# Output projection of a hybrid decoder layer: the first block's products split in halves, squares and loads put in another order

## The edit

The convolution half of block 0 is squared and summed before the last attention batch, and its products for seven of the eight outputs stand right behind that batch. The last pair of heads is normalized by quarters of the tokens: the first on VectorE, the others on GpSimd; the waits of each block are for its quarters alone. Block 0's attention products then complete the open sums in their banks. The squares and sums of blocks 1 to 4 come earlier in the order, those of blocks 3 and 4 ahead of fold A's and fold B's products or evacuations; block 3 comes before cross-attention's first sum. Fold B's evacuations go 12 to ScalarE and 4 to VectorE, instead of 8 and 8. The load of w_xq waits for the first residual block, and residual blocks 2 to 4 wait for w_xq. The banks' turn is fitted to this. The diff is cut to its core; most removed lines are left out.

```diff
+    sqo_a0 = v3(sb("sqo_a0", 62016, 4 * EBW, BF16), 4)
...
+    bank_turn = S_BANK[1:4] + [O_BANK[2 * (gr % 2) + h] for gr in (N_GR - 2, N_GR - 1) for h in range(2)] + S_BANK[0:1]
+    for key in (("ost", 0, 0), ("ost", 0, 1), ("ost", 1, 0)):
+        bank_no[key] = S_BANK[0]
...
+        bank_no[key] = bank_turn[len(placed) % 8]
...
+    def place_ost(j):
+        for half in range(2):
+            place(("ost", j, half))
...
+    place(("ost", 1, 1))
+    place_ost(2)
...
+    place_ost(3)
...
+    place_ost(4)
+    place_o(3)
...
+    fold_on = ["act" if m % 2 == 0 else "dve" for m in range(16)] + ["dve" if m % 4 == 3 else "act" for m in range(16)]
+    fold_ev = [(on, fold_on[:m + 1].count(on)) for m, on in enumerate(fold_on)]
+    def fold_at(on):
+        return fold_on.count(on)
+    def mixed_at(j):
+        return 1, 12 + min(j, 3)
...
+        def ostat(j, half):
+            pe.wait_ge(s_osq, 2 * j + half + 1)
+            b = bank_no["ost", j, half]
+            sums(b, sqo_a0 if (j, half) == (0, 1) else sqo3[half], 4, EB[j][1], s_ost)
+            free[b] = (s_oln, 2 * j + half + 1)
+        def half_of(j, half, oc, b):
+            e0, n = EB[j]
+            for c in range(4):
+                m = t.matmul(bank(b, n), lhsT=w_out3[:, 4 * (1 - half) + c, oc * 128:(oc + 1) * 128],
+                             rhs=mix3[half][:, c, e0:e0 + n], start=(half, c) == (0, 0), stop=(half, c) == (1, 3))
+            return m
...
+                half_of(j, 0, oc, b)
+                half_of(j, 1, oc, b).then_inc(s_og, 1)
...
+        ostat(0, 0)
+        av(N_BT - 1)
+        pe.wait_ge(s_mx, 1)
+        pe.wait_ge(d_wout, 16)
+        for oc in range(7):
+            half_of(0, 0, oc, take(bank_no["op", 0, oc]))
+            if oc == 3:
+                ostat(0, 1)
+        ostat(1, 0)
+        pe.wait_ge(s_mx, 2)
+        for oc in range(8):
+            b = bank_no["op", 0, oc]
+            if oc == 6:
+                ostat(1, 1)
+            if oc == 7:
+                half_of(0, 0, oc, take(b))
+            half_of(0, 1, oc, b).then_inc(s_og, 1)
+            free[b] = (s_oadd, oc + 1)
...
+            on, at = fold_ev[m]
+            free[b] = (s_fea if on == "act" else s_fed, at)
...
             sums(b, sqf3, 8, n, s_fst)
             free[b] = (s_fln, j + 1)
-        ostat(0)
-        oproj(0)
+        def ostats(j):
+            for half in range(2):
+                ostat(j, half)
+        ostats(2)
         oproj(1)
+        ostats(3)
         fold_A()
         oproj(2)
+        ostats(4)
+        oproj(3)
         xstat(0)
-        oproj(3)
         fold_B()
         oproj(4)
         xstat(1)
-        pe.wait_ge(s_fea, 16)
-        pe.wait_ge(s_fed, 16)
+        pe.wait_ge(s_fea, fold_at("act"))
+        pe.wait_ge(s_fed, fold_at("dve"))
         for j in range(NEB + 1):
             if j < NEB:
                 pe.wait_ge(s_hq, j + 1)
...
+            act.wait_ge(s_acc, hp_grp[hp] - (k == 0))
+            a.activation(out=part, in_=part, func=AF.Ln, bias=vcol(C_TINY)).then_inc(s_aln, 1)
...
+                act.wait_ge(s_acc, hp_grp[hp])
+                a.activation(out=den[:, 0:2], in_=den[:, 0:2], func=AF.Ln, bias=vcol(C_TINY)).then_inc(s_aln0, 1)
+                act.wait_ge(s_aln0, hp + 1)
...
+        def osq(j, half):
+            e0, n = EB[j]
+            m = 2 * j + half
+            if half == 1:
+                act.wait_ge(s_attn3, mixed_at(j)[0])
+                act.wait_ge(s_attn, mixed_at(j)[1])
+            if j >= 1 and m != 3:
+                act.wait_ge(s_ost, m - 1)
+            a.activation(out=sqo3[half][:, :, 0:n], in_=mix3[half][:, :, e0:e0 + n], func=AF.Square).then_inc(s_osq, 1)
+        def ors(j, half):
+            m = 2 * j + half
+            act.wait_ge(s_ost, m + 1)
+            if j >= 1:
+                act.wait_ge(s_ors, m - 1)
+            if j >= 2:
+                act.wait_ge(s_mx, m - 3)
+            rstd(("ost", j, half), EB[j][1], 512.0, lno[half], rso[half][j % 2], s_oln, m + 1, s_ors)
...
+                if n == N_BT - 2:
+                    osq(0, 0)
...
+            for k in range(16):
+                if fold_on[k] != "act":
+                    continue
...
+                a.activation(out=A3[:, k // 2, 512 * (k % 2):512 * (k % 2) + 512], in_=ps(("A", k), 512), func=AF.Copy).then_inc(s_fea, 1)
+                if k == 2:
+                    ors(3, 0)
+                    ors(3, 1)
...
+            for k in range(16):
+                if fold_on[16 + k] != "act":
+                    continue
...
+                a.activation(out=B3[:, k // 2, 512 * (k % 2):512 * (k % 2) + 512], in_=ps(("B", k), 512), func=AF.Copy).then_inc(s_fea, 1)
...
+        act.wait_ge(s_attn, 12)
+        n0 = EB[0][1]
+        a.activation(out=sqo_a0[:, 0:3, 0:n0], in_=attnT3[:, 0:3, 0:n0], func=AF.Square)
+        ors(0, 0)
+        recip_of(3, 0)
+        recip_of(3, 1)
+        recip_of(3, 2)
+        act.wait_ge(s_attn3, 1)
+        a.activation(out=sqo_a0[:, 3, 0:n0], in_=attnT3[:, 3, 0:n0], func=AF.Square).then_inc(s_osq, 1)
+        ors(0, 1)
+        osq(1, 0)
+        osq(1, 1)
+        ors(1, 0)
+        recip_of(3, 3)
+        osq(2, 0)
+        ors(1, 1)
+        osq(2, 1)
+        ors(2, 0)
+        ors(2, 1)
+        osq(3, 0)
+        osq(3, 1)
...
+        osq(4, 0)
+        osq(4, 1)
...
+        ors(4, 0)
+        ors(4, 1)
...
+        def onorm(j, half):
...
+            dve.wait_ge(s_ors, 2 * j + half + 1)
+            if half == 1:
+                dve.wait_ge(s_attn3, mixed_at(j)[0])
+                dve.wait_ge(s_attn, mixed_at(j)[1])
+            part = mix3[half][:, :, e0:e0 + n]
+            scaled(part, part, 4, (C_GCONV, C_GATT)[half], rso[half][j % 2][:, 0:n]).then_inc(s_mx, 1)
+        def oadd(j, ocs=range(8)):
...
+            for oc in ocs:
...
+            dve.wait_ge(s_attn, 15)
+            for k in range(16):
+                if fold_on[k] != "dve":
+                    continue
...
+                v.tensor_copy(out=A3[:, k // 2, 512 * (k % 2):512 * (k % 2) + 512], in_=ps(("A", k), 512)).then_inc(s_fed, 1)
+                if k == 5:
+                    onorm(2, 1)
...
+            for k in range(16):
+                if fold_on[16 + k] != "dve":
+                    continue
...
+                v.tensor_copy(out=B3[:, k // 2, 512 * (k % 2):512 * (k % 2) + 512], in_=ps(("B", k), 512)).then_inc(s_fed, 1)
...
+        onorm(0, 0)
+        dve.wait_ge(s_ard, 13)
+        v.tensor_tensor(out=attnT3[:, 3, 0:2], in0=acc3[1][:, 0, 0:2], in1=acc3[1][:, 1, 0:2], op=ALU.mult)
+        num, rec = by_token(acc3[1], 0)
+        v.tensor_tensor(out=v3(attnT3[:, 3, 2:514], 128), in0=num, in1=rec, op=ALU.mult).then_inc(s_attn3, 1)
+        onorm(0, 1)
+        oadd(0, range(0, 2))
+        onorm(1, 0)
+        oadd(0, range(2, 5))
+        onorm(1, 1)
+        oadd(0, range(5, 8))
+        onorm(2, 0)
...
+        onorm(3, 0)
+        onorm(3, 1)
...
+        oadd(3)
+        onorm(4, 0)
+        onorm(4, 1)
+        evac_B()
...
+        def finish(hp, k):
...
+            pool.wait_ge(s_ard, 4 * hp + k + 1)
+            if k == 0:
+                g.tensor_tensor(out=attnT3[:, hp, 0:2], in0=acc[:, 0, 0:2], in1=acc[:, 1, 0:2], op=ALU.mult)
+            num, rec = by_token(acc, k)
+            g.tensor_tensor(out=v3(attnT3[:, hp, 2 + 512 * k:514 + 512 * k], 128), in0=num, in1=rec, op=ALU.mult).then_inc(s_attn, 1)
+        for hp in range(3):
...
+                finish(hp, k)
...
+        finish(3, 1)
+        finish(3, 2)
...
+        pool.wait_ge(d_xres[0], 16)
...
+        finish(3, 3)
...
+            if j == 2:
+                sp.wait_ge(s_ost, 2)
+                sp.wait_ge(d_wxq, 16)
```

More of the change, by code:

```diff
@@ L193, in build_program @@
     s_attn, s_attn3 = sem("attn_pool"), sem("attn_dve")
+    s_aln0 = sem("aln0_act")
     s_osq, s_ost, s_oln, s_ors, s_mx = sem("osq_act"), sem("ostat_pe"), sem("oln_act"), sem("orstd_act"), sem("mixed_dve")
@@ L351, in build_program @@
     wdn_turn = sorted(range(8), key=lambda pos: (wdn_after[pos], DOWN_ORDER.index(pos)))
+    bank_turn = S_BANK[1:4] + [O_BANK[2 * (gr % 2) + h] for gr in (N_GR - 2, N_GR - 1) for h in range(2)] + S_BANK[0:1]
+    for key in (("ost", 0, 0), ("ost", 0, 1), ("ost", 1, 0)):
+        bank_no[key] = S_BANK[0]
     def place(key):
-        bank_no[key] = len(placed) % 8
+        bank_no[key] = bank_turn[len(placed) % 8]
         placed.append(key)
@@ L360, in place_o @@
     def place_o(j):
-        if j + 1 < NEB:
-            for half in range(2):
-                place(("ost", j + 1, half))
         for oc in range(8):
             place(("op", j, oc))
+    def place_ost(j):
+        for half in range(2):
+            place(("ost", j, half))
     def place_fold(what):
@@ L369, in place_fold @@
             place((what, k))
-    for half in range(2):
-        place(("ost", 0, half))
     place_o(0)
+    place(("ost", 1, 1))
+    place_ost(2)
     place_o(1)
+    place_ost(3)
     place_fold("A")
```

(99 more changed lines are left out.)

## The program it belongs to

```python
q, k, v, gate_b, gate_c, x_in = jnp.split(rms_norm(x, g_mix) @ w_in, ...)
attn = dilated_window_attention(q, k, v, ...)          # three patterns, merged
conv = gate_b * causal_dwconv(gate_c * x_in, w_short_conv)
mixed = concatenate([rms_norm(attn, g_attn_out), rms_norm(conv, g_conv_out)], -1)
x = x + mixed @ w_out                                   # the output projection
x = x + memory_cross_attention(rms_norm(x, g_xattn), ...)
x = x + conv_ffn(rms_norm(x, g_ffn), ...)
return rms_norm(x, g_final)
```

## The kernel as it stood

| | before |
|---|---|
| median of 3 runs | 1175.3 us (1173.88 to 1177.84) |
| profiled execution | 1174.0 us, span of its slowest core 1172.4 us |
| TensorE busy (matmul) | 1076.1 us, 92% of the span |
| VectorE busy | 689.2 us, 59% |
| ScalarE busy | 557.9 us, 48% |
| GpSimd busy | 223.4 us, 19% |

### Profiler output for the unedited kernel

The page is one execution under the profiler, slowest core; times in us unless marked ns, Lnnn a source line. Parts: engine busy times, 40 slices in busy tenths (PEclk is TensorE's granted clock), DMA queues, the critical chain, the costliest instruction groups (busy, mean ns, idle before and its releaser), DMA issues.

```text
span 1172.4 us, 21430 instructions; the slowest of 8 cores (1163.1 to 1172.4 us)
## 1 busy us (share of the span) xinstructions
PE 1076.1 (92%) x7744; PEld 618.0 (53%) x7744; DVE 689.2 (59%) x1146; ACT 557.9 (48%) x843; POOL 223.4 (19%) x217
## 2 busy tenths in 40 slices
PE   3898999999988859899999999999999998899996
PEld 1454566677666536455555544444444444455553
DVE  0553543355888867654565787777777777212324
ACT  2434433334898873526454555555555555112111
POOL 2423111110033300000000133333333333200000
PEclk9998999999988969899999999999999999899999
DMA  9894533227200279403000011122222221902223
GB/s 217 184 229 122 143 72 86 44 91 158 75 3 3 30 140 211 126 1 54 1 1 1 1 30 32 30 37 37 37 37 37 37 37 22 162 15 58 58 58 115
DMA packets 28262, 83.10 MB, mean 71 GB/s; under 512 B 2176, under 2 KB 16640, under 8 KB 25344
## 3 DMA queue, kind: packets, MB, share of 16 engines
q0 software_dynamic: 9744, 35.68, 19.0%
q1 hardware_dynamic: 18416, 46.06, 13.3%
HBM read 104.82 MB, written 12.58 MB: 100 GB/s over the span
## 4 chain that ended last, share of the span: by engine, by line
PE 56%; ACT 14%; issue 10%; DVE 10%; POOL 5%; DMA 4%; ACTq 0%; DVEq 0%; POOLq 0%; SPq 0%
PE psall L429 37%; PE psall L705 13%; POOL act L1316 5%; ACT tv L951 3%; ACT tg L951 3%; PE psall L550 3%; DVE tv L1202 3%; ACT e_sb L824 3%; DVE tg L1198 2%; DMA xs<-xb 2%; PE psall L511 2%; ACT tg L939 2%; DMA w_in<-w_in 1%; DVE hN L987 1%; DVE e_sb L1080 1%
## 5 line engine op out<-in xcount | busy, mean ns | idle before, releaser
L429 PE MATMUL psall<-hf,wup 128*128 128x412 bf16 (+1 forms) x1760 | 323.4, 336 | 12.4 <-DVE tg L1202 2.6
L429 PEld LDWEIGHTS psall<-hf,wup 128*128 128x128 bf16 x1760 | 164.2, 97 | 171.2 <-issue 48.8
L1316 POOL TENSOR_TENSOR act<-tg,tv 128x410 bf16<-128x410 f32 (+1 forms) x110 | 116.0, 1054 | 347.7 <-ACT tg L939 347.7
L429 PE MATMUL psall<-hN,w_in 128*128 128x384 bf16 (+3 forms) x1152 | 170.7, 309 | 0.0
L705 PE MATMUL psall<-act,wdn 128*128 128x410 bf16 (+1 forms) x880 | 160.7, 339 | 6.5 <-POOL act L1316 6.5
L951 ACT ACTIVATE tg<-psall,vecs 128x410 f32<-128x410 f32 (+1 forms) x110 | 76.2, 693 | 150.7 <-POOL act L1316 144.4
L429 PEld LDWEIGHTS psall<-hN,w_in 128*128 128x128 bf16 x1152 | 112.9, 98 | 55.4 <-issue 0.4
L705 PEld LDWEIGHTS psall<-act,wdn 128*128 128x128 bf16 x880 | 86.1, 98 | 75.9 <-issue 8.6
L1198 DVE SCALAR_TENSOR_TENSOR tg<-psall,vecs,tg 128x410 f32<-128x410 f32 (+1 forms) x110 | 70.8, 644 | 79.6 <-ACT tg L951 79.6
L824 ACT ACTIVATE e_sb<-psall 128x1024 bf16<-128x1024 f32 x96 | 94.7, 1022 | 16.1 <-PE psall L511 14.8
L987 DVE SCALAR_TENSOR_TENSOR hN<-xs,vecs,rstd 128x384 bf16<-128x384 f32 (+2 forms) x72 | 50.1, 761 | 74.2 <-ACT rstd L724 74.2
(11 more groups left out here) (122 smaller groups left out, 1316.9 us busy)
## 6 DMA issues: line engine op xcount, KB each, us to landing
wup<-w_up POOLq DMA_DIRECT2D x22, 512.0 KB, 6.2
xs<-xb SPq DMA_DIRECT2D x7, 1536.0 KB, 9.3
yT<-xres SPq DMA_DIRECT2D x16, 410.0 KB, 5.5
w_in<-w_in POOLq DMA_DIRECT2D x6, 1024.0 KB, 13.4
wdn<-w_down POOLq DMA_DIRECT2D x8, 704.0 KB, 13.2
xres<-xT SPq DMA_DIRECT2D x3, 1640.0 KB, 49.4
xs<-xb SPq DMA_DIRECT2D x4, 1024.0 KB, 6.6
V<-vscr SPq DMA_DIRECT2D x2, 2048.0 KB, 13.5
```

The source lines that it names most:

```text
L429: m = t.matmul(out, lhsT=lhsT, rhs=rhs, start=i == 0, stop=i == len(pairs) - 1)
L1316: g.tensor_tensor(out=act_of(j, q)[:, 0:n], in0=tg[i % 2][:, 0:n], in1=tv[i % 2][:, 0:n], op=ALU.mult).then_inc(s_ab, 1)
```

## Timing with the edit

Faster: a run takes 1.0% less time than it did.

The changed kernel takes 1163.9 us against 1174.6 us before, medians of four runs each on one chip; the ratio is 0.9896 with a 95% interval of 0.9877 to 0.9914. It is faster, by 12.2 us of 1174.6 (10.1 to 14.4). The ratio is taken over fast runs alone and leaves out one run of the changed kernel in the chip's slower state (1274.8 us), so it is not the quotient of the medians, which differ by 10.7 us. The profiled execution took 1163.67 us; its slowest core has a span of 1162.1 us.

The account below looks back on a forecast made before the run. TensorE was taken to bound this stretch. 8 us from the first block plus most of 4.0 and 4.9 from later squares made about 17; less 2.5 for loads, 14.5 us gained: 1160.8 us, range 1156.0 to 1168.0.

Parts of the forecast that it names:

- First block: Block 0's products and sums behind the attention: predicted to end near 443 us, 8 us earlier than before.
- Later squares: TensorE at 470 to 480 and 490 to 500 us: squares ahead of the folds give back most of 4.0 and 4.9 us.
- The loads: w_xqT starts only after the first residual block, near 432 us, and blocks 2 to 4 wait for it: 2.5 us lost.
- The bound on the other side: Chained loads 15 to 20 us late, outputs hold all eight banks, TensorE idles at lower clock: 1180 us; slower given 0.03.

## Looking back

### Why the prediction was right, and where two of its terms were not

The kernel was forecast at 1160.8 us and took 1163.9. The cause of the gain is that TensorE no longer stands still for squares between the attention and cross-attention: that stretch went from 103.7 to 87.6 us, 16.1 us. TensorE's waits in it fell from 16.6 to 6.4 us; the other 5.9 us are, as an estimate, what the lower clock that followed the waits had cost (the 16 sums of blocks 0 and 1 alone took 5.9 us, where 16 at 0.174 us are 2.8). Putting the squares of blocks 3 and 4 back where they stood brought 8.0 of the 16.1 us back (1171.9 us). The other 8.1 us are left, by subtraction, to the rest of the change, the first block above all. With only block 0's convolution products put back beside the attention products the stretch took 3.6 us more; no run puts the early squares, the normalization by quarters or the new split of fold B's evacuations back alone, and the stretch from fold B on took 18.1 us with either split. Of the gain 3.1 us were lost again at the start of the down-projection, to the turn of the banks; with only the down-projection's banks renamed the kernel took 1160.7 us.

- **First block, forecast 8 us.** The sum was a wait of 3.5 us for Ln, Exp and scaling, 13.0 us of products and sums, 2.2 for the lower clock and about 1 of waiting. TensorE waited 3.42; the first 16 products took 4.2 us, where 16 at the higher clock take 2.8, so the lower clock cost about 1.4 instead of 2.2; and the wait of 0.96 was for block 1's squares, not for the attention half. Block 0 ended 19.9 us after the attention instead of 28.3: 8.4 us. Right, and in the main for the reason given. The convolution products placed early make 5.3 us of it: with them beside the attention products the block ended at 25.2.
- **What came behind it.** The sum stopped at block 0's end. In the changed kernel block 1's products start 22.9 us after the attention, before 29.6: 6.6 us. So about 1.8 us were given back, most of it in waits of 0.32 us for block 2's squares and 1.15 for the scaling of block 1's attention half.
- **Later squares, forecast most of 8.9 us.** The sum was 4.0 us lost from 470 to 480 us and 4.9 from 490 to 500, both put down to squares issued behind folded products. From fold A to fold B the kernel went from 44.0 to 32.8 us; 8 sum products moved out of the stretch, 1.4 us at 0.171 each, which leaves 9.8. Granted clocks of 0.83 and 0.66 became 1.00. Putting the order back raised the stretch to 42.3 us. The size held. That reading fits block 3 alone: block 4's squares stood behind cross-attention's first sum, for which ScalarE was idle 9.30 us, and 1.0 us of TensorE's wait for them lies before 490 us, outside the two stretches that were added up. The 0.171 us is 20.00 us over 117 matmuls, some of which the window's edges cut; from start to start they take 0.173 to 0.174. The Trainium skill, page "TensorE: Matmul & The Clock Gate", section "Wait — 56ns, not 53.3ns?", gives a start-to-start time of the columns over 1.2 or 2.4 GHz, 2.5 ns more at the higher; for 410 columns that would be an estimate of 342 and 173 ns, and the trace of the kernel before agrees, with 0.341 us from start to start at the lower clock and 0.173 to 0.174 at the higher.
- **The loads, forecast to take 2.5 us back.** This step failed. It read the old times to landing, 28.8 us for w_xq and 18.5 for the first residual block, as lasting. With the loads in a row they took 18.8 and 10.3 us, and w_xq was there 5.4 us before fold A began, so it ended no wait. Nothing was lost; without the two waits between loads the kernel took 1165.0 us.
- **The banks, not forecast.** The diff gives the banks another turn and takes the banks of three sums out of it. Bank 0, which the first down product takes, thereby went from the gate half of the last up-projection item but one to that of the last. TensorE waited 9.5 us there instead of 6.4, on every core about one item's period, 3.06 us. That the forecast came within 3.1 us is thus partly luck: a term of 2.5 us that did not exist stood for one of 3.1 that was not seen.

The bound on the other side, loads so late that all banks fill up, did not come near: from fold A to the first score the one wait for a bank is 0.53 us within fold A, for a bank that held sums of block 3. What stays open is a small rest: with the squares of blocks 3 and 4 put back, fold A to fold B took 42.3 us, and before 44.0; where these 1.7 us went was not tried.

### What to carry to other kernels

Where a norm's squares stand in an engine's queue behind work that nobody needs yet, TensorE pays twice, in the wait and in the lower clock after it: with two blocks' squares put back it waited 6.9 us for squares instead of 1.3, and two stretches of 10 us were granted 0.83 and 0.87 of the clock instead of 1.00. Read both from the windows and move the squares ahead. The squares can also stand behind a wait and not behind work, as block 4's did behind cross-attention's first sum, with ScalarE idle. A change to how banks are dealt out moves every later stage that names its banks by number: after it, look at the first product of each stage and at who last held its bank. The Trainium skill, page "Perfetto Trace Analysis", section "Matmuls" under "Optimizing Tensor Performance", advises to rotate independent groups of matmuls through the banks so that evacuation overlaps. The trace agrees within a stage: in the changed kernel's up-projection, 338 us through eight banks in turn, TensorE waits 2.9 us in all for VectorE. It also shows that where a stage enters the rotation is worth 3.1 us by itself.

### What the runs showed that was not expected

The same two loads landed in 18.8 and 10.3 us when put in a row and in 28.8 and 18.5 when issued together, so a time to landing belongs to what else was in flight. With the two waits between loads taken out again, w_xq took 27.2 us, as a median of eight cores, where it took 27.9 in the kernel before and 18.4 in a row. And the profile's releaser of a wait can be a bystander: in the kernel before it named GpSimd's multiplication for the 6.50 us ahead of the down-projection, while renaming bank numbers alone moved the start of that stage by 3.1 us. On its slowest core TensorE started 0.40 us after VectorE's tap on the bank had ended, and on five of the eight cores 0.25 us after it, before GpSimd's multiplication was through.
